# The self layer of a two-layer decoder with a new start, a ring of o/z and v tiles, and transposes by DMA

**Trace summary.** One profiled execution on the slowest core, in us unless ns is written; L12 is line 12 of the kernel. 1 busy time (PEld: TensorE's weight loads), 2 busy tenths in 40 slices (PEclk: granted clock), 3 DMA queues, 4 the chain that ended last, 5 costly groups with the idle time before them and its releaser, 6 DMA issues.

```text
span 2744.1 us, 47518 instructions; the slowest of 8 cores (2721.8 to 2744.1 us)
## 1 busy us (share of the span) xinstructions
PE 2589.2 (94%) x13827; PEld 1304.1 (48%) x13827; DVE 1907.1 (69%) x3318; ACT 1038.9 (38%) x2299; POOL 165.4 (6%) x311
## 2 busy tenths in 40 slices
PE   7999999999999999999999999999999999947997
PEld 3555555555555664444444444444444444423443
DVE  3545454545544446773889898888999999957777
ACT  1444444444444442332434343333444444423111
POOL 1001000000000100000000000000000000000000
PEclk9999999999999999999999999999999999978999
DMA  9704224231304227885556676776767776470453
GB/s 153 130 9 71 37 44 86 43 68 25 56 10 81 49 63 213 225 221 122 97 96 110 108 114 105 112 113 102 116 116 117 112 107 108 85 197 33 163 184 131
DMA packets 416778, 283.50 MB, mean 103 GB/s; under 512 B 356240, under 2 KB 380688, under 8 KB 412432
## 3 DMA queue, kind: packets, MB, share of 16 engines
q1 hardware_dynamic: 395792, 180.26, 30.5%
q0 software_dynamic: 20736, 100.21, 22.0%
HBM read 239.00 MB, written 50.07 MB: 105 GB/s over the span
## 4 chain that ended last, share of the span: by engine, by line
PE 59%; DVE 15%; issue 10%; DMA 8%; SPq 3%; ACT 3%; DVEq 1%; ACTq 0%; POOL 0%; POOLq 0%
PE PS L831 19%; PE PS L817 10%; PE PS L741 10%; PE PS L695 7%; PE PS L751 5%; DVE M L1229 5%; DMA M<-M 4%; DVE M L1064 3%; PE PS L875 3%; PE PS L843 2%; SPq L1480 2%; DVE M L1241 2%; DMA M<-xT 1%; DVE M L1256 1%; DMA y<-M 1%
## 5 line engine op out<-in xcount | busy, mean ns | idle before, releaser
L831 PE MATMUL PS<-M 128*128 128x512 bf16 x4096 | 977.2, 381 | 0.0
L1229 DVE TENSOR_TENSOR_SCAN M<-M 128x513 f32<-128x513 f32 (+3 forms) x640 | 695.5, 1094 | 148.2 <-ACT M L1014 134.3
L831 PEld LDWEIGHTS PS<-M 128*128 128x128 bf16 x4096 | 397.1, 98 | 457.8 <-issue 8.3
L1014 ACT ACTIVATE M<-PS 128x512 f32<-128x512 f32 (+3 forms) x640 | 341.1, 534 | 491.5 <-PE PS L843 413.7
L817 PE MATMUL PS<-M 128*128 128x512 bf16 x2048 | 461.2, 385 | 32.3 <-DVE M L1164 17.2
L741 PE MATMUL PS<-M 128*128 128x512 bf16 x2048 | 483.5, 379 | 0.2 <-ACT M L930 0.2
L1241 DVE TENSOR_TENSOR M<-M 128x512 bf16<-128x512 f32 (+3 forms) x640 | 364.0, 589 | 0.0
L817 PEld LDWEIGHTS PS<-M 128*128 128x128 bf16 x2048 | 200.9, 99 | 280.0 <-issue 51.6
L741 PEld LDWEIGHTS PS<-M 128*128 128x128 bf16 x2048 | 195.0, 98 | 196.8 <-issue 0.3
L695 PE MATMUL PS<-M 128*128 128x512 bf16 x1024 | 247.2, 389 | 20.6 <-DMA M<-xT 19.4
L751 PE MATMUL PS<-M 128*128 128x256 bf16 x2048 | 244.5, 273 | 0.0
(11 more groups left out here) (122 smaller groups left out, 1860.1 us busy)
## 6 DMA issues: line engine op xcount, KB each, us to landing
M<-b_wp POOLq DMA_DIRECT2D x64, 512.0 KB, 6.2
y<-M SPq DMA_DIRECT2D x59, 512.0 KB, 3.3
M<-a_g POOLq DMA_DIRECT2D x8, 2048.0 KB, 17.1
M<-x SPq DMA_DIRECT2D x32, 512.0 KB, 5.0
M<-y SPq DMA_DIRECT2D x22, 512.0 KB, 5.2
M<-M SPq DMA_TRANSPOSE x680, 2.9
M<-a_qk POOLq DMA_DIRECT2D x16, 512.0 KB, 9.0
M<-a_v POOLq DMA_DIRECT2D x8, 1024.0 KB, 22.9
```

What stands on the lines that cost most here:

```text
L831: mm = P_.matmul(PS[bank][:, :], lhsT=WR[u % 4][:, c, :], rhs=XTv[:, tb, c, :], start=(c == 0), stop=(c == KC - 1))
L1014: A_.activation(out=U[n % NU][:, 512 - w:512], in_=PS[n % 3][:, 0:w], func=AF.Sigmoid, scale=-SCALE).then_inc(sem("us"), 1)
L1229: V.tensor_tensor_scan(out=rev(P[ps], 512 - w, 513), data0=rev(U[us], 512 - w, 513), data1=d1, initial=init, op0=ALU.mult, op1=ALU.max).th ...
```

**Starting point.**

| | before |
|---|---|
| time, median of the runs | 2746.94 us |
| the profiled execution's own time | 2745.14 us |
| its span, slowest of 8 cores | 2744.1 us (the others from 2721.8) |
| TensorE busy over the span | 2589.2 us (94%) |
| VectorE, ScalarE, GpSimd busy | 1907.1, 1038.9, 165.4 us |
| 0 to 100 us: TensorE busy, DMA busy share | 78.8 us, about 1.0 |
| 300 to 500 us (chunk steps): TensorE, VectorE, ScalarE busy | 196.5, 100.5, 86.0 us |
| 1100 to 1250 us (out projection): TensorE busy, DMA busy share | 147.1 us, 0.84 |

**Computes.**

```python
def _mlstm_layer(x, w_in, gate_b, conv_w, conv_b, head_g, w_out, ln_g, ln_b):
    u = jnp.einsum("bsd,de->bse", x, w_in)
    qk, v, o, z, gates = jnp.split(u, [2 * QK_A, 2 * QK_A + V_A, 2 * QK_A + 2 * V_A, 2 * QK_A + 3 * V_A], axis=-1)
    qk = jax.nn.silu(_causal_depthwise_conv(qk, conv_w, conv_b))
    q, k = jnp.split(qk, 2, axis=-1)
...
    h = _mlstm_chunkwise(qh, kh, vh, ig_h, lf_h)                          # [B,H,S,DV]
    mu = jnp.mean(h, axis=-1, keepdims=True)
    hc = h - mu
    h = hc * lax.rsqrt(jnp.mean(hc * hc, axis=-1, keepdims=True) + LN_EPS)
    h = h.transpose(0, 2, 1, 3).reshape(bsz, s, V_A).astype(x.dtype) * head_g
    h = jax.nn.sigmoid(o) * h * jax.nn.silu(z)
    y = jnp.einsum("bse,ed->bsd", h, w_out)
    return _layernorm(ALPHA * x + y, ln_g, ln_b)
```

**Modification.** The start: the four q/k weights of heads 0 and 1 come as one tensor in four pieces beside the pieces of the first token block, and the four q/k blocks of token blocks 0 and 1 are computed abreast, each with its own bank; then come the o/z and v tiles of the first eight token tiles, and the other token blocks follow with theirs. All 16 tiles of head 0 are made ahead of the first chunk step. Their results wait in a ring of 19 slots; the remaining 112 tiles are spread over the chunk steps so that the lead shrinks, and slots that come free are overwritten by the out projection's weights. The transposes of TensorE in the self layer are gone: the keys of four chunks are transposed by one DMA (`ktr`), `mid_a` holds the tile as it is, and `ldmid` transposes while it loads. The scale of the head norm, which ScalarE applied as it moved the transposed tile, is multiplied into the gate on GpSimd (`gx`).

```diff
+        self.gbank, self.vbank, self.slot, self.slotof = [], [], {}, {}
+        self.busy, self.ring, self.slots = {}, 0, 19
...
+    def bank(self):
+
+        self.ring += 1
+        return (self.ring - 1) % 7
+
+    def qk_block(self, h, w, tb, first=False):
         j = len(self.qk)
         self.qk.append((h, w, tb))
         self.qkord[h, w, tb] = j
...
+    def abreast(self, gens):
+
+        for _ in range(4):
+            for g in gens:
+                next(g)
+
+    def g_tile(self, m, first=False):
+        self.gbank.append(self.bank() if first else (1, 7)[m % 2])
+        for c in range(0, KC, 4):
+            self.e("g", m, c, c + 4)
+            if c + 4 < KC:
+                yield None
+        self.slot[m] = x = min(y for y in range(self.slots) if y not in self.busy)
+        self.busy[x] = m
+        self.slotof.setdefault(x, []).append(m)
+        self.e("gx", m)
+        yield None
+
+    def v_tile(self, m, first=False):
+        self.vbank.append(self.bank() if first else 2)
+        for c in range(0, KC, 8):
+            self.e("v", m, c, c + 8)
+            if c + 8 < KC:
+                yield None
+        self.e("vx", m)
+        yield None
+
+    def gv_stream(self):
+        for m in range(NT, NN):
+            yield from self.g_tile(m)
+            yield from self.v_tile(m)
+            if m % NT == NT - 1:
+                if m // NT + 2 < NH_A:
+                    self.e("ldg", m // NT + 2)
+                if m // NT == 6:
+                    self.e("ldwoa", 2, -1)
+
...
+        heads = [(h, w) for h in range(2) for w in range(2)]
+        e("ldhg", 0)
+        e("ldhg", 1)
+        for tb in range(4):
+            if tb < 2:
+                self.abreast([self.qk_block(h, w, tb, True) for h, w in heads])
+                e("gif", tb)
+                self.flush_silu()
+            else:
+                e("gif", tb)
+                if tb == 3:
+                    e("gate1")
+                for x, (h, w) in enumerate(heads):
+                    for _ in self.qk_block(h, w, tb, True):
+                        pass
+                    if x:
+                        was = self.pend.pop(0)
+                        self.sil.append(was)
+                        e("silu", was)
+                    if tb == 3 and x < 3:
...
+            if tb == 0:
                 continue
-            if 0 <= n + 1 < NN:
+            if tb == 1:
+                self.abreast([self.g_tile(m, True) for m in range(4)])
+                gens = [self.v_tile(m, True) for m in range(4)]
+                for _ in range(2):
+                    for g in gens:
+                        next(g)
+                for m in tiles:
+                    for _ in self.g_tile(m, True):
+                        pass
+                    for _ in self.v_tile(m, True):
+                        pass
...
+        e("ldg", 2)
+        qks, gvs = self.qk_stream(), self.gv_stream()
+        ktr = 0
+        woa = {0: (14, 30), 1: (4, 92)}
+        for i in range(2):
+            e("ktr", i)
+        e("sc", 0)
+        e("kp", 0)
+        given = 0
+        for n in range(NN + 1):
+            want = min(672, (516 * (n + 1)) // 100 if n < 100 else 516 + 6 * (n - 99)) - given
+            given += want
+
+            def fill(x):
+                for _ in range(x):
+                    next(gvs, None)
+
+            if n + 1 < NN:
                 e("sc", n + 1)
-            if m < NN:
-                e("g", m, 0, 8)
+            if given < 672 or want:
+                fill(want // 2)
             else:
                 self.opfill("A", 1)
-            if 0 <= n + 1 < NN:
-                e("kt", n + 1)
-            if 0 <= n < NN:
+            if n + 1 < NN:
+                e("kp", n + 1)
+            if n < NN:
                 e("st", n)
-            if 0 <= n - 1 < NN:
+            if n >= 1:
                 e("ob", n - 1)
-            if m < NN:
-                e("g", m, 8, KC)
-                e("gx", m)
-                e("v", m)
+            if given < 672 or want:
+                fill(want - want // 2)
             else:
                 self.opfill("A", 4 if n < NN else 3)
-            if 0 <= n - 1 < NN:
+            if n >= 1:
                 e("oc", n - 1)
-            if 0 <= n < NN:
+            if n < NN:
                 e("oa", n)
+                del self.busy[self.slot[n]]
             self.flush_silu()
             if n >= 4:
                 next(qks, None)
-            if m >= NN and n < NN:
+                next(qks, None)
+            if n >= NN - 2 and n < NN:
                 self.opfill("A", 1)
-            if n >= 0 and n % 16 == 13 and n // 16 + 2 < NH_A:
-                e("ldg", n // 16 + 2)
...
+            for nb in list(woa):
+                low, start = woa[nb]
+                if n >= start and self.free_slots(low) is not None:
+                    e("ldwoa", nb, self.free_slots(low))
+                    self.slots = low
+                    del woa[nb]
...
-        VX = [al(VW) for i in range(4)]
-        GT = [al(256, F32) for i in range(4)]
-        TO = [al(256, F32) for i in range(2)]
+        VX = [al(VW) for i in range(4)] + [mv(160 * K - 1600 * (i + 1), VW) for i in range(15)]
...
-        MT = [al(256) for i in range(3)]
+        KN = [al(512).rearrange("p (t d) -> p t d", t=4) for i in range(3)]
+        HGR = [al(256, F32) for i in range(2)]
...
-            def kt(n):
-                h, t, b, sl, col = blk(n)
-                take("PT", "kt", n)
-                pe.wait_ge("iv", 1)
-                P_.transpose(out=PT[:, 0:128], in_=KT[:, b, sl], identity=IDB).then_inc(sem("kt"), 1)
...
-            def oc(n):
-                take("PT", "oc", n)
-                pe.wait_ge("mk", n + 1)
-                for half in range(2):
-                    mm = P_.transpose(out=PT[:, 512 + half * 128:640 + half * 128],
-                                      in_=MK[n % 2][:, half * 128:(half + 1) * 128], identity=IDB)
-                mm.then_inc(sem("mtp"), 1)
+                    P_.matmul(PS[6][:, 0:257], lhsT=KP[n % 2], rhs=VX[plan.slot[n]], start=True, stop=True).then_inc(sem("st"), 1)
...
+            def kp(n):
                 h, t, b, sl, col = blk(n)
-                ac.wait_ge("kt", n + 1)
+                i = n // 4
+                ac.wait_ge(f"d_kn{i % 3}", 16 * (i // 3 + 1))
                 ac.wait_ge("ca", 3)
                 if n >= 2:
                     ac.wait_ge("st", sts(n - 2))
-                A_.activation(out=KP[n % 2], in_=PT[:, 0:128], func=AF.Copy, scale=WW[:, col:col + 1]).then_inc(sem("kp"), 1)
...
-                ac.wait_ge("mtp", n - 1)
+                ac.wait_ge(f"d_mk{p}", 16 * (n // 2))
                 A_.activation(out=MK[p], in_=HB[p], func=AF.Copy, scale=SS[p][:, 2:3]).then_inc(sem("mk"), 1)
-
-            def oc(n):
-                h, m = n // NT, n % 3
-                ac.wait_ge("mtp", n + 1)
-                ac.wait_ge("iv", 6)
-                ac.wait_ge(f"d_mt{m}", 16 * (n // 3))
-                for half in range(2):
-                    hc = 2 * h + half
-                    ev = A_.activation(out=MT[m][:, half * 128:(half + 1) * 128],
-                                       in_=PT[:, 512 + half * 128:640 + half * 128], func=AF.Copy, scale=HG[:, hc:hc + 1])
-                ev.then_inc(sem("mt"), 1)
 
...
-                V.scalar_tensor_tensor(out=HB[p], in0=PS[nb][:, 0:256], scalar=BMV[p][:, 0:1], in1=GT[n % 4],
+                ve.wait_ge("gm", n + 1)
+                V.scalar_tensor_tensor(out=HB[p], in0=PS[nb][:, 0:256], scalar=BMV[p][:, 0:1], in1=GT[plan.slot[n]],
                                        op0=ALU.subtract, op1=ALU.mult).then_inc(sem("oa"), 1)
...
+            for c in range(4):
+                if c >= 2:
+                    po.wait_ge(f"d_xt{c % 2}", 16)
+                ldxt(0, c, 4 * c, 4)
+                if c >= 2:
+                    po.wait_ge(f"d_wq0{c % 2}", 16)
+                G.dma_start(out=WQ0[:, :, 512 * c:512 * (c + 1)], in_=a_qk0[c]).then_inc(sem(f"d_wq0{c % 2}"), 16)
...
+            for x in range(2):
+                po.wait_ge(f"d_xt{x}", 32)
+                ldxt(1, x, 8 * x, 8)
+            for c in range(4):
+                if c < 2:
+                    po.wait_ge(f"d_xt{c}", 48)
+                else:
+                    po.wait_ge(f"d_g0{c % 2}", 16)
+                G.dma_start(out=WAG[0][:, 4 * c:4 * c + 4, :], in_=a_g[0][:, 4 * c:4 * c + 4, :]).then_inc(sem(f"d_g0{c % 2}"), 16)
+            for c in range(2):
+                po.wait_ge(f"d_g0{c}", 32)
+                G.dma_start(out=WAV[0][:, 8 * c:8 * c + 8, :], in_=a_v[0][:, 8 * c:8 * c + 8, :]).then_inc(sem(f"d_v0{c}"), 16)
+            for tb in range(2, 4):
+                for x in range(2):
+                    if tb == 2:
+                        po.wait_ge(f"d_v0{x}", 16)
+                    else:
+                        po.wait_ge(f"d_xt{x}", 16 + 16 * tb)
+                    ldxt(tb, x, 8 * x, 8)
```

(151 more changed lines are left out.)

169 lines of the change are left out of this document (71 added, 98 removed).

**Outcome.** Run time stayed within half a per cent, down by 0.28%.

The kernel after takes 2738.93 us where the kernel before takes 2747.04 us in the same comparison: a ratio of 0.9972, with a 95% interval of 0.9959 to 0.9984. That is a small gain, and it is the sum of larger parts of both signs.

The account below looks back on a forecast made before the run. The prediction took TensorE to bound the chunk steps and to be only co-critical in the out projection, beside a chain of waits through SyncE's queue. Its sum was 2747 - 40 + 28 = 2735 us, between 2694 and 2778 us.

Parts of the forecast that it names:

- 40 us gained on TensorE in the chunk steps and the start: Chunk steps and start: about 34 us from removed transposes and their waits, plus 6 us at the start, together about 40 us.
- 384 transposes cost 21 us by columns: TensorE, self layer: each removed 128-column transpose costs about 0.055 us, judged from a 0.22 us matmul of 512 columns; together 21 us.
- The 13.3 us in which they waited for ScalarE go too: TensorE, self layer: the removed transposes' 13.3 us of waiting for ScalarE also disappears, making about 34 us with their own cost.
- what was added in the chunk steps ran far ahead and cost nothing: Chunk steps: GpSimd's extra multiply and the 32 key transposes run far ahead and cost nothing.
- The start gives 6 us back: Start: of 20.6 us waiting for first loads, 6 us is regained by reordered work; the first 4 MB must still come.
- The transposing load lengthens the loop of the out projection by 5 us for each two tiles, 28 us in all: Out projection: the 28.4 us two-tile loop grows 5 us, about seven times: 35 us lost, less slack, entered as 28 us.
- The strongest way to end slower: Transposing loads collide with stores, x loads and stream transposes; each of 16 tiles takes 6 us more, 2803 us in total.

**Why the prediction was right in its total and wrong in its terms.**

The forecast was 2735 us: 40 us gained on TensorE in the chunk steps and the start, 28 us lost to the transposing load in the out projection. The measured time, 2738.93 us against 2747.04 us before, is close to it by luck: two errors cancel. The chunk steps and the start gained 18.7 us and not 40, and the out projection lost 7.2 us and not 28. The main cause of so small a gain is not the out projection. It is two waits that the change put into the chunk steps: VectorE's wait for the load of a head's norm scale, and ScalarE's wait for the store of the mixed tile (the finished, gated tile of a chunk). With both taken away (the halving of the scale two chunk steps after its load, three buffers of the mixed tile in place of two) the ratio to before is 0.9867 in place of 0.9972, which is 29 us. The two feed each other: by the start of the last v tile, moving the halving alone gained 11.8 us, the third buffer alone 2.8 us, and both together 25.3 us.

1. "384 transposes cost 21 us by columns": right. Put back as idle transposes in the kernel with both waits taken away, they move the start of the last v tile by 20.2 us and the ratio from 0.9867 to 0.9932. It was right to take the price from the columns at the pace of long matmuls (7.08 us for 32 of 512 columns) and not from the mean of 218 ns in the profile, which runs to a modelled end and overlaps the neighbours.

2. "The 13.3 us in which they waited for ScalarE go too": they went, and were worth more than that. In the trace of the kernel before (start, duration, line) a v tile of 16 matmuls holds TensorE for 1.75 us when the transposes behind it need not wait, and for 2.15 us when they wait:

```profile
387.01 1.91 PE L751 MATMUL PS<-M 128*128 128x256 bf16 x16
388.76 0.28 PE L789 MATMUL PT<-M 128*128 128x128 bf16 x2
...
394.49 1.91 PE L751 MATMUL PS<-M 128*128 128x256 bf16 x16
396.64 0.27 PE L789 MATMUL PT<-M 128*128 128x128 bf16 x2 [0.24 <-ACT M L961]
```

The delay is 0.40 us, of which the profile counts 0.24 us as waiting; the other 0.16 us lie within the modelled end of the last matmul. With 48 such waits that is 7.7 us more, 21.0 us in all. But other waits came, and here is the step that failed. The prediction held that what was added in the chunk steps ran far ahead and cost nothing, and it looked at the key transposes and at GpSimd's multiply, which indeed cost nothing: with the two waits taken away, and with both of these still in place, TensorE is busy for 671.0 of 671 us from 300 to 971 us. It did not look at who frees a buffer after the change. Before, a TensorE transpose emptied the mixed tile within the chunk step, and a late store had three buffers of its own: the trace of the kernel before has stores that landed after up to 14.6 us (median 1.5 us), and nothing waited for them. After, the store itself frees one of two buffers, and a 64 KB store that lands in 1.6 us (median) took 19.5 us while 5 MB of weights were loading. Likewise the scale of the next head, a new load, was awaited by VectorE in the chunk step that issued it; that wait was up to 9.2 us long, and all of VectorE's work for the chunk stood behind it. On the slowest core TensorE's waits in the chunk steps came to 24.7 us (16.9 to 26.7 us over the 8 cores), and the granted clock was 0.74 in the 20 us slice with the longest, where eight matmuls took 3.27 us in place of 1.73. By the stage (the last v tile starts at 1017.3 us before, 998.6 after, 973.3 with both waits taken away) the change could have gained 44.0 us there and gained 18.7: 25.3 us were lost. Core by core the loss is 18.5 to 31.8 us, and by and large the cores that wait longest lose most.

3. "The start gives 6 us back": about right in size, wrong in how. The waits for the first loads did not shrink (20.6 us before, 21.8 after). But by 150 us the new order had done 13 more matmuls of 512 columns and 48 more of 256, and the old one some 46 small ones of chunk steps: worked out at 0.216, 0.109 and 0.05 to 0.11 us each, that is 8.0 against 3.6 us, a gain of some 4 us: an estimate from one core of each.

4. "The transposing load lengthens the loop of the out projection by 5 us for each two tiles, 28 us in all": right in the mechanism, too large by a factor of about four to seven. The loop grew from some 28.4 to some 30.4 us. The out projection is 7.2 us longer after the change, and with the waits of the chunk steps gone it is 4 us longer than with a plain load. The price had been taken from the transpose of the same size that was there, which holds SyncE's queue for 4.6 us and takes 6.6 us to land; issue and landing were partly added up. The new one holds the queue for about 3 us in place of 0.47, but its data move meanwhile: it lands 0.8 us later than the plain load (5.4 against 4.6 us). Beside it the transpose of the stream and the stores of y land later too (7.5 against 6.6 us, 3.9 against 3.4 us). What counted here in the chain of waits was the time from issue to landing, not the hold of the queue.

5. The strongest way to end slower was a collision of the transposing loads with the other transfers of the out projection, for 6 us on each tile. It did not come. A collision of transfers did come, in the chunk steps, where the DMA engines were busy for 0.23 to 0.38 of the time by stretches: the average hid bursts such as the three weight loads, 5 MB in all, that GpSimd issued within 1.2 us at 797 us.

The terms now add up: of the 44.0 us that the chunk steps and the start could gain, 20.2 are the transposes, 21.0 the delays by their waits and about 4 the start, 45 us in all. What stays open: of the 7.2 us lost in the out projection, the transposing load is 4 us by the two points in the traces and 7 us by the times, whose intervals overlap, so its size is not settled, and what it leaves of the 7.2 us was not traced. The start was not undone alone. No run moved or split the weight loads: that the two small transfers land late because of them is read from the traces, and was not tested.

**What to carry to other kernels.**

When a step between an engine and a store is removed, ask what frees the buffer afterwards: a store that landed late without harm becomes a wait of the engine that writes the buffer, and it needs as many buffers as its longest landing lasts, not its median. Put the wait for a new small load where its value is needed, not beside its issue, above all on an engine that works in order for the critical path. And a right total is no proof of the terms: measure at two or three points inside the program before the sum is believed.

**What the runs showed of the hardware.**

A small transfer issued by SyncE landed four to twelve times later while large loads issued by GpSimd were on the way: the 64 KB store after 19.5 us in place of 1.6 us, the transpose of the keys after 12.1 in place of 2.4 us, the 128 KB load of the scale after 11.1 in place of 3.0 us. In the chunk steps after the change (180 to 970 us, slowest core) every store that took over 5 us ran beside a weight load of 1 or 2 MB. From 795 to 825 us the GpSimd queue moved 4.18 MB in 271 packets and SyncE's 0.11 MB in 225 (queue: packets, MB, share of 16 engines):

```profile
q0 software_dynamic: 271, 4.18, 84.1%
q1 hardware_dynamic: 225, 0.11, 1.8%
```

That is 15 KB against 0.5 KB in a packet. If the DMA engines take the two queues in turn, a packet each, then at the 144 GB/s of that stretch each of the 16 engines needs 1.7 us for a large packet, and the 128 rows of a store, 8 to an engine, would wait some 14 us: an estimate from these rows, near what was measured, not a test. The division of the 128 rows among the engines is assumed in it. The Trainium skill, page "DMA: Bandwidth & Descriptors", section "Queues, rings and completion order", says that each DMA engine goes round the queue rows and drains a whole packet before it switches; the late landings here fit that, and no run tests it.

The other surprise is how little a transposing load from HBM costs: 5.4 us to land for 512 KB against 4.6 us plain. The Trainium skill, page "Advanced Engine Details and Errata", section "X-Bar Transpose (TRN2)", has transposing DMAs as fast as regular ones, at about 90% of a plain copy's bandwidth; here they were 0.8 us slower to land and held SyncE's queue for about 3 us in place of 0.47.
